# A two-layer hybrid mixer trunk: transposes moved from TensorE to VectorE and DMA, latent weights in full chunks, the gelu's cubic off GpSimd

### What is the reference?

```python
def hybrid_layer(x, ...):
    h = rmsnorm(x, pre_g)
    pr = split_columns(jnp.einsum('bsd,de->bse', h, w_in))     # mixers' columns + 4 merge gates
    ya = gmlp_branch(gelu(u), gelu(v), ...) * silu(a_z)
    yb = mla_branch(...) * silu(b_z)      # latent attention: q = rmsnorm(c_q) @ w_uq, kv = rmsnorm(c_kv) @ w_ukv
    yc = dsa_branch(...) * silu(c_z)      # indexer, top-k keys
    yd = swa_sink_branch(...) * silu(d_z) # banded attention of 8 heads with sinks
    gates = sigmoid(pr['gate'])
    merged = sum(gates[b] * (y_b @ w_branch[b]) for b in range(4))
    return x + rmsnorm(merged @ w_out, post_g)
```

### What was edited?

Six parts:

- The latent weights are laid out on the host with all columns without rotary positions first. They come in 5 full chunks instead of 8 smaller ones. The columns of q and k without rotary positions are computed already turned (`turned_chunk`: weights as the left operand, 256 positions as columns), so their 16 transposes per layer on TensorE are left out.
- The banded probabilities (`pt0`, `pt1`; 8 and 16 transposes per layer) are turned by VectorE in blocks and DMA, into the same `probT`. Their use moves to the gate groups 8 and 10.
- The first three quarters of the merged tile (`mt0` to `mt2`, 24 transposes per layer) are turned in the same way; the last quarter stays with TensorE.
- The loads of the residual are issued one by one in gate groups 12 to 15 instead of after them.
- Some roundings (`splits`) of ScalarE stand between the parts of a softmax instead of behind it.
- The argument of the gelu's tanh is made by ScalarE (Square) and VectorE (one pass), not by three passes on GpSimd.

```diff
-LATENT = 8
+LATENT = 5
...
-            if LATENT0 <= j < LATENT0 + LATENT // 2:
-                return KC, B_HEADS * QW // 2
-            if LATENT0 + LATENT // 2 <= j < LATENT0 + LATENT:
-                return 1, B_HEADS * KVW // 2
+            if j == LATENT0 + 2:
+                return BKT, B_HEADS * B_ROPE
+            if LATENT0 <= j < LATENT0 + LATENT:
+                return KC, B_HEADS * B_NOPE
...
+                if GATE0 + 15 * CG + 8 <= j < GATE0 + 15 * CG + 8 + 8:
+                    sp.wait_ge(dve_s.sem, dve_s.at(l, "mt2"))
+                    move(m2_turned, m2_blocks, j - (GATE0 + 15 * CG + 8), m2_moved)
+                if GATE0 + 7 * CG + 9 <= j < GATE0 + 7 * CG + 9 + 8:
+                    sp.wait_ge(dve_s.sem, dve_s.at(l, "pt0"))
+                    move(p0_turned, p0_blocks, j - (GATE0 + 7 * CG + 9), p0_moved)
+                if GATE0 + 9 * CG + 7 <= j < GATE0 + 9 * CG + 7 + 8:
+                    sp.wait_ge(dve_s.sem, dve_s.at(l, "pt1"))
+                    sp.wait_ge(pe_s.sem, pe_s.at(l, "D6a"))
+                    move(p1_turned, p1_blocks, j - (GATE0 + 9 * CG + 7), p1_moved)
...
+                            n, rest = divmod(j - (GATE0 + 12 * CG + 5), 5)
+                            if rest == 0 and 0 <= n < NG:
+                                sp.wait_ge(dve_s.sem, dve_s.at(l, "yD"))
+                                if l > 0:
+                                    sp.wait_ge(x_stored, l * (NG * 16))
+                                load_residual(sp, out if l > 0 else x, n)
...
-                link(pool.tensor_tensor(gelu_arg, uv, uv, ALU.mult))
-                pool.sem_inc(pool_waited, 1)
-                link(pool.tensor_scalar(gelu_arg, gelu_arg, GELU_C, 1.0, ALU.mult, ALU.add))
-                pool.tensor_tensor(gelu_arg, gelu_arg, uv, ALU.mult).then_inc(*pool_s.did("gelu"))
...
+                act.activation(gelu_arg, uv, ACT.Square).then_inc(*act_s.did("gsq"))
...
-                splits(l, j, j + 4)
+                for t in range(TT):
+                    splits(l, j + t, j + t + 1)
+                    dve.wait_ge(act_s.sem, act_s.at(l, "gsq"))
+                    last = dve.scalar_tensor_tensor(out=gelu_arg[:, t], in0=gelu_arg[:, t], scalar=1.0 / GELU_C, in1=uv[:, t],
+                                                    op0=ALU.add, op1=ALU.mult)
+                last.then_inc(*dve_s.did("garg"))
+                splits(l, j + 2, j + 4)
...
+            def merged_hi(l, n, moved, src, seen):
+                act.wait_ge(moved, l * 256 + 256)
+                act.wait_ge(mm_done, l * CHUNKS + seen + 1 + SLOTS)
+                for i in range(2):
+                    k = 4 * n + 2 * i
+                    last = act.activation(lhs[:, 0, k:k + 2].rearrange("p k s -> p (k s)"), src[:, i], ACT.Copy)
+                last.then_inc(*act_s.did(f"M{n}"))
...
-                splits(l, j, j + 2)
+                splits(l, j, j + 3)
+                merged_hi(l, 2, m2_moved, m2_turned, GATE0 + (GATES - 1) * CG + 5)
+                splits(l, j + 3, j + 5)
...
+                        if G > 12:
+                            dve.wait_ge(dve_drained, l * DRAINS + DR_GATE + G + PAIRS)
+                            blocks_turned((m0_blocks, m1_blocks, m2_blocks)[G - 13],
+                                          wide[:, :, (G - 13) * NW:(G - 12) * NW]).then_inc(*dve_s.did(f"mt{G - 13}"))
...
+                def turned_chunk(j, left, k0, nk, b0, first, last):
+                    lo_seen(pe, l, j)
+                    wh, wl = (wslot(w, slot_of(l, j), (nk, B_HEADS * B_NOPE)) for w in (w_hi, w_lo))
+                    for k in range(nk):
+                        hi, lo = (left[:, i, k0 + k] for i in range(2))
+                        for h in range(B_HEADS):
+                            d = slice(h * B_NOPE, (h + 1) * B_NOPE)
+                            o = bank(b0 + h // 2, (h % 2) * SEQ, SEQ)
+                            a, z = first and k == 0 and h % 2 == 0, last and k == nk - 1
+                            pe.matmul(o, wh[:, k, d], hi, start=a, stop=False, skip_group_check=True)
+                            pe.matmul(o, wl[:, k, d], hi, start=False, stop=False, skip_group_check=True)
+                            mm = pe.matmul(o, wh[:, k, d], lo, start=False, stop=z, skip_group_check=True)
+                    mm.then_inc(mm_done, 1)
+                turned_chunk(j, yT[:, 0], 0, KC, 2, True, False)
+                turned_chunk(j + 1, yT[:, 0], KC, KC, 2, False, True)
+                chunk(l, j + 2, j + 2, yT[:, 0], 0, BKT, B_HEADS * B_ROPE, 0, True, True)
+                turned_chunk(j + 3, yT[:, 1], 0, KC, 2, True, True)
+                chunk(l, j + 4, j + 4, yT[:, 1], 0, KC, B_HEADS * B_V, 0, True, True)
...
-                    if G == 7:
-                        seen(act_s, "D2")
-                        turn_prob(0, D_HEADS, 4, 0).then_inc(*pe_s.did("D4"))
...
-                    if G == 9:
-                        seen(act_s, "D5")
-                        seen(dve_s, "D5")
+                    if G == 10:
+                        seen(dve_s, "zr1")
+                        seen(dve_s, "D6a")
+                        pe.wait_ge(p1_moved, l * 256 + 256)
                         weigh_turned(1, 4).then_inc(*pe_s.did("D6b"))
...
                     if G == 8:
-                        seen(act_s, "D3")
-                        turn_prob(1, D_HEADS, 4, 0).then_inc(*pe_s.did("D5"))
+                        seen(act_s, "D3")
+                        pe.wait_ge(p0_moved, l * 256 + 256)
+                        weigh_turned(0, 6).then_inc(*pe_s.did("D6a"))
...
-                    if G == GATES - 1:
-                        turn_heads(4, wide, 8).then_inc(*pe_s.did("M0"))
...
-                turn_heads(4, wide[:, :, 2 * NW:3 * NW], 4).then_inc(*pe_s.did("M1"))
+                seen(dve_s, "M1")
```

More of the change, by code:

```diff
@@ L67 @@
 POOL_LO = [GATE0 + 2 * CG + 6, GATE0 + 2 * CG + 8, GATE0 + 3 * CG, GATE0 + 3 * CG + 2, GATE0 + 3 * CG + 5]
-assert MW * MG == MIX and CHUNKS % SLOTS == 0 and LATENT0 % SLOTS == 0 and MW % 2 == 0
+assert MW * MG == MIX and MW % 2 == 0
 LAT_GROUPS = 4
@@ L81 @@
              "C1", "C2", "C3", "C4", "C5", "C6", "C7",
[L82 to L86, removed]
+             "D2", "D3", "D6a", "D6b", "M3", "out3"])
+ACT_STEPS = (["ss", "gsq", "gelu", "zA", "B1", "zB", "yA", "B3k", "B3q", "B4", "zC", "B5", "zD",
+              "C1", "yB", "C2", "C3", "C4", "C5", "C6", "yC", "D2", "D3", "zT0", "zT1", "yD",
+              "M0", "M1", "M2", "M3"] + [f"sq{n}{t}" for n in range(4) for t in range(2)])
+DVE_STEPS = (["rn", "garg", "A1", "gelu", "vn", "zA", "Bn", "A2", "yAt", "B1", "yA", "zB", "ikn", "B4max",
               "B5", "B6", "yBt", "zC", "zD", "C1", "yB", "C3", "sel0", "C4", "sel1", "C5max", "dt", "C6", "C7", "yCt",
-              "yC", "D2max", "zr0", "D4", "D6a", "D3max", "zr1", "D5", "D6b", "yD", "M0", "M1", "M2"] +
+              "yC", "D2max", "zr0", "pt0", "D3max", "zr1", "pt1", "D6a", "D6b", "yD", "mt0", "mt1", "mt2", "M0", "M1", "M2", "M3"] +
              [f"og{n}" for n in range(3)])
-POOL_STEPS = ["gelu", "kr", "q", "c", "d"]
+POOL_STEPS = ["kr", "q", "c", "d"]
 HEADS = [f"hT{b}" for b in range(8)]
@@ L177, in trunk @@
         d_moved = sem("d_moved")
+        m0_moved = sem("m0_moved")
+        m1_moved = sem("m1_moved")
+        m2_moved = sem("m2_moved")
+        p0_moved = sem("p0_moved")
+        p1_moved = sem("p1_moved")
         first_x, first_loaded, first_hi, warm = sem("first_x"), sem("first_loaded"), sem("first_hi"), sem("warm")
@@ L196, in part @@
             return proj[:, t, COL[name]:COL[name] + w]
+        uv = proj[:, :, 0:2 * BW]
         gelu_arg = wide[:, :, 0:2 * BW]
-        lat_q = wide[:, :, 0:B_HEADS * QW]
-        lat_kv = wide[:, :, 768:768 + B_HEADS * KVW]
+        lat_q = wide[:, :, 0:B_HEADS * B_ROPE]
+        lat_v = wide[:, :, 768:768 + B_HEADS * B_V]
         q_rope = wide[:, :, 1792:2048]
@@ L246, in wslot @@
             nk, n = shape
-            return buf[:, slot].rearrange("p (k n) -> p k n", k=KC)[:, 0:nk, 0:n]
+            return buf[:, slot].rearrange("p (k n) -> p k n", k=max(nk, KC))[:, 0:nk, 0:n]
         def gcol(l, k):
@@ L281, in trunk @@
         d_blocks, d_turned = in_rows(proj[:, 1, 0:1536]), in_rows(rows(0, 6).rearrange("p k s -> p (k s)"))
+        m0_blocks, m0_turned = in_rows(proj[:, 1, 0:1024]), in_rows(proj[:, 0, 2048:3072])
+        m1_blocks, m1_turned = in_rows(proj[:, 1, 1024:2048]), in_rows(proj[:, 0, 3072:4096])
+        m2_blocks, m2_turned = in_rows(proj[:, 1, 2048:3072]), in_rows(proj[:, 0, 4096:5120])
+        p0_blocks, p0_turned = in_rows(proj[:, 1, 0:1024]), in_rows(probT[:, 0:1024])
+        p1_blocks, p1_turned = in_rows(proj[:, 1, 0:2048]), in_rows(probT)
         block = ctx.enter_context(nc.Block())
@@ L311, in moves, with load @@
                     move(d_turned, d_blocks, j - (GATE0 + 4 * CG + 11), d_moved)
-            def load(l, j, slot, src):
```

(155 more changed lines are left out.)

80 lines of the change are left out of this document (26 added, 54 removed).

### Where does the old version spend its time?

The page is one execution under the profiler, slowest core; times in us unless marked ns, Lnnn a source line. Parts: engine busy times, 40 slices in busy tenths (PEclk is TensorE's granted clock), DMA queues, the critical chain, the costliest instruction groups (busy, mean ns, idle before and its releaser), DMA issues.

```text
span 1699.2 us, 20030 instructions
## 1 busy us (share of the span) xinstructions
PE 1684.0 (99%) x7846; PEld 1399.5 (82%) x7846; DVE 1045.5 (62%) x1310; ACT 777.2 (46%) x1002; POOL 202.3 (12%) x229
## 2 busy tenths in 40 slices
PE   9999999999999999999999999999999999999997
PEld 7888888888888888888788888888888888888886
DVE  6568566667665655455574695656775655455555
ACT  6444444454444444444364434444444444444442
POOL 1020128420000000000010200293200000000000
PEclk9999999999999999999999999999999999999999
DMA  9765675655865766666576657647559656666663
GB/s 333 219 188 182 178 211 159 186 164 174 212 185 157 224 195 188 198 211 209 173 240 195 187 166 196 206 149 197 152 183 216 186 169 207 196 193 195 217 202 133
DMA packets 206462, 328.32 MB, mean 193 GB/s; under 512 B 49248, under 2 KB 100704, under 8 KB 206112
## 3 DMA queue, kind: packets, MB, share of 16 engines
q1 hardware_dynamic: 204352, 320.26, 63.2%
q0 software_dynamic: 1728, 6.50, 1.4%
q10 hardware_dynamic: 288, 0.28, 0.1%
HBM read 318.07 MB, written 4.19 MB: 190 GB/s over the span
## 4 chain that ended last, share of the span: by engine, by line
PE 94%; DVE 4%; ACT 2%; issue 0%; DMA 0%; SPq 0%; ACTq 0%; DVEq 0%
PE ps L1457 30%; PE ps L1459 29%; PE ps L1458 29%; DVE w_lo L876 2%; PE ps L1473 2%; PE ps L1501 1%; ACT w_hi L544 1%; ACT area L574 1%; PE ps L1524 1%; DVE wide L991 0%; DVE mx L953 0%; PE ps L1699 0%; PE ps L1537 0%; DMA raw<-in_w_in_dram 0%; PE ps L1598 0%
## 5 line engine op out<-in xcount | busy, mean ns | idle before, releaser
L876 DVE TENSOR_TENSOR w_lo<-raw,w_hi 128x1024 fp32r<-128x1024 f32 (+1 forms) x581 | 730.5, 1268 | 599.6 <-ACT w_hi L544 598.0
L544 ACT ACTIVATE w_hi<-raw 128x1024 fp32r<-128x1024 f32 (+2 forms) x591 | 615.5, 1049 | 811.8 <-PE ps L1459 734.6
L1457 PE MATMUL ps<-w_hi,lhs 128*128 128x512 f32 (+1 forms) x2024 | 790.3, 390 | 4.0 <-DVE w_lo L876 2.0
L1459 PE MATMUL ps<-w_hi,lhs 128*128 128x512 f32 (+1 forms) x2024 | 785.0, 388 | 0.0
L1458 PE MATMUL ps<-w_lo,lhs 128*128 128x512 f32 (+1 forms) x2024 | 784.9, 388 | 0.0
L1457 PEld LDWEIGHTS ps<-w_hi,lhs 128*128 128x128 f32 x2024 | 379.9, 188 | 85.7 <-issue 5.8
L1459 PEld LDWEIGHTS ps<-w_hi,lhs 128*128 128x128 f32 x2024 | 379.9, 188 | 77.0
L1458 PEld LDWEIGHTS ps<-w_lo,lhs 128*128 128x128 f32 x2024 | 380.1, 188 | 74.7
L1457 PE MATMUL ps<-w_hi,yT 128*128 128x512 f32 (+1 forms) x304 | 116.7, 384 | 0.0
L1459 PE MATMUL ps<-w_hi,yT 128*128 128x512 f32 (+1 forms) x304 | 116.6, 383 | 0.0
L1458 PE MATMUL ps<-w_lo,yT 128*128 128x512 f32 (+1 forms) x304 | 116.5, 383 | 0.0
(11 more groups left out here) (185 smaller groups left out, 783.2 us busy)
## 6 DMA issues: line engine op xcount, KB each, us to landing
raw<-in_w_in_dram SPq DMA_DIRECT2D x256, 512.0 KB, 4.4
raw<-in_w_in_dram SPq DMA_DIRECT2D x191, 502.0 KB, 4.5
raw<-in_w_branch_dram SPq DMA_DIRECT2D x64, 512.0 KB, 4.0
raw<-in_w_out_dram SPq DMA_DIRECT2D x64, 512.0 KB, 4.6
area<-area SPq DMA_DIRECT2D x96, 32.0 KB, 3.5
raw<-in_b_w_uq_dram SPq DMA_DIRECT2D x8, 384.0 KB, 3.4
wide<-in_x_dram SPq DMA_DIRECT2D x4, 512.0 KB, 8.0
raw<-in_b_w_ukv_dram SPq DMA_DIRECT2D x8, 256.0 KB, 2.7
```

Of the source, the lines that this page charges most:

```text
L544: act.activation(wslot(w_hi, s, n), wslot(raw, s, n), ACT.Copy).then_inc(hi_done, 1)
L876: dve.tensor_tensor(wslot(w_lo, s, n), wslot(raw, s, n), wslot(w_hi, s, n).bitcast(F32), ALU.subtract).then_inc(lo_done, 1)
L1457: pe.matmul(o, hi, wh[:, k], start=a, stop=False)
L1459: mm = pe.matmul(o, lo, wh[:, k], start=False, stop=z)
```

### How long did it take before?

| what | before |
|---|---|
| time, median of 3 | 1700.69 us |
| profiled execution: its time / its span | 1700.96 / 1699.2 us |
| TensorE busy | 1684.0 us (99%), granted clock 0.998 |
| VectorE busy | 1045.5 us (62%) |
| ScalarE busy | 777.2 us (46%) |
| GpSimd busy | 202.3 us (12%) |
| DMA | 328.32 MB, mean 193 GB/s |

### What did the forecast say?

TensorE, busy 99% of the span, was taken to bound the kernel: 1700.7 - 14.0 (transposes) + 1 (latent steps) - 2 (stalls) + 2.5 (new waits) = about 1688 us, between 1683 and 1695.

### What happened to the run time?

New time over old: 0.991, so faster.

The kernel takes 1685.87 us after the change (median, 1684.45 to 1687.13) against 1700.87 us before (four runs each; 1700.69 was the median of the first three): a ratio of 0.991 (95% interval 0.9898 to 0.9922), 15.0 us less. The profiled execution took 1687.09 us with a span of 1685.3 us, so the two profiles, 13.9 us apart in span, show a little less than the medians do. Of the four executions after, two lie near 1684.5 us and two near 1687.1 us, so the median stands between two pairs, and the profiled execution is one of the longer pair.

What follows compares the result with a forecast made beforehand.

Steps and rivals of the forecast that it cites:

- The transposes free 14.0 us at 0.109 us each: On TensorE: 128 transposes in two layers (latent heads, banded probabilities, merged tile) go, 0.109 us each, removing 14.0 us.
- The latent projections cost about 1 us more by their steps: TensorE's latent work per layer goes from 13.8 to 14.2 us, with 0.12 us estimated at 256 columns; about +1 us in all.
- Waits give back 2 us: Small TensorE stalls behind VectorE's splits (cubic off GpSimd) and behind the short latent chunks shrink: -2 us.
- the two places that the prediction named: Stalls behind the splits on VectorE beside GpSimd's cubic, and behind the short latent chunks; together -2 us.
- The prediction's reading of the splits as 2.9 us each: Splits on VectorE took 2.9 us each (5 in 14.59 us) and should come back to about 1.3 us.
- New waits cost 2.5 us, at the second probabilities and at the third merged tile: Late last pieces may make TensorE wait at the tenth gate group's start and early in the output projection: +2.5 us.
- The sum, 1688 us with 1683 to 1695: Whole kernel: 1700.7 - 14.0 + 1 - 2 + 2.5 = about 1688 us; 0.79 for faster.
- The way to the slower side: 256-column matmuls step at 0.17 us (+10 us), both new waits reach 3 us per layer (+12 us): about 1706 us; slower 0.04.

### Why was the prediction right?

The main cause is TensorE's own work: the change takes 128 transposes of 128 x 128 from an engine that is busy 99% of the span. Put back as idle transposes of constants (16 in each of the last four gate groups of a layer), with everything else left as after the change, they brought the kernel from 1685.87 to 1699.91 us, which is the time before within 0.1% (ratio 0.9995, 0.9986 to 1.0004). The executions of both kernels scatter by about 3 us; their profiled spans, 1685.3 and 1699.2 us, are 13.9 us apart. Point by point:

- *The transposes free 14.0 us at 0.109 us each.* Right: the idle ones cost 14.0 us between medians, 0.110 us each. The record of one lasts 273 ns; in a row they start 0.11 us apart, and only that counts. The Trainium skill ("TensorE: Matmul & The Clock Gate", part 4 on the transpose mode) states about 275 ns for a bf16 one in a kernel. The f32 records here are as long. As a price for each of 128 it would have given 35 us by estimate, and the run with idle ones shows 14.0.
- *The latent projections cost about 1 us more by their steps, 0.12 us at 256 columns as an estimate.* Right: the step is 0.12 us, and the matmuls of a layer take about 0.4 us more. The gap behind them went, though: before, the last one started at 217.87 us and the next group's first at 218.75 us, 0.66 us over the step. So the stage came out 0.2 us shorter in each layer (14.46 to 14.26 us), and the gap belongs to the next point.
- *Waits give back 2 us.* Right in kind, somewhat too small. Three long steps of each layer went: the one behind the latent chunks (0.66 us over the usual step), the one behind the splits that GpSimd slowed (at 109.33 us, 0.58 instead of 0.22 us), and the one behind the first softmax of the latent attention (at 281.65 us, 0.61 instead of 0.22 us). The steps right behind them were long too. With these it is about 0.7, 0.5 and 0.5 us a layer, 3.4 us in all; the two places that the prediction named gave 2.4 of it, the softmax was not among them. That fuller latent chunks and moved roundings ended their two was not tested by undoing either alone. The prediction's reading of the splits as 2.9 us each was wrong: it is the mean of three stretched ones (2.91 to 5.62 us) and two of 1.19 us. They were worth little: with the cubic alone back on GpSimd, three splits in a layer again took 2.91 to 5.61 us, and the kernel took 1686.67 us, 0.8 us more, which is within the scatter of the executions; the steps of TensorE that it made long cost 0.9 us. The Trainium skill ("GPSIMD Engine Reference", section 1 on specifications) says that GpSimd shares its SBUF interfaces with VectorE, and that VectorE's instructions with two SBUF inputs contend for them. The split reads two, and the trace agrees: 1.21 us alone, 2.91 to 5.62 us beside a pass of GpSimd.
- *New waits cost 2.5 us, at the second probabilities and at the third merged tile.* Right in place, and near in size. In the profile after, TensorE waited 0.46 and 1.37 us in the two layers for the probabilities' last piece and 0.60 us in layer 0 for a split that stood behind the merged tile's pieces. Measured by steps, against the same matmuls of the kernel with the pieces sent earlier, where both waits are missing, that is 2.2 and 0.6 us, 2.8 us together. Sending the probabilities' pieces three loads earlier made the kernel 1.8 us faster by the medians (1684.03 us). The size is not steady: in the profiles of three more kernels that leave these pieces as they are, the recorded waits for them sum to 1.1, 1.2 and 2.2 us, and the one at the merged tile ranges from none to 0.15 us in the two of them that keep its new route.
- *The sum, 1688 us with 1683 to 1695.* The time was 1685.87 us, 2 us lower: the long steps that went were worth 3.4 and not 2 us, and the median lies 1.2 us below the profiled execution (1687.09 us) to which the terms below belong. The terms by steps, -14.0 + 0.9 - 3.4 + 2.2 + 0.6, make -13.7 us beside 13.9 us between the two profiled spans; the first matmul that waited for a split started 0.2 us earlier at the kernel's beginning. The 15.0 us between the medians hold one thing more: the executions after lie between 1684.45 and 1687.13 us, and the profiled one was among the longest. With the pieces sent earlier all lay between 1683.72 and 1684.35 us, which suggests that the waits for late pieces made that spread; it was seen in few executions only.
- *The way to the slower side.* Neither part came: the 256-column matmuls did not step at 0.17 us, and no new recorded wait was longer than 1.4 us. The 1706 us of that case do not follow from its own terms, which give 1707 to 1708 us if the two waits of 3 us stand in place of the 2.5 us, and 1710 us if they are added to the 1688.

Undoing one part agrees with the count: with the merged tile's 48 transposes alone back on TensorE the kernel took 1690.64 us, 4.8 us more, where 48 x 0.109 is 5.2 us. In the profiled spans the kernels with and without these 48 are 3.9 us apart, which is about 5.2 us less the waits that also went (the 0.60 us at the merged tile, and 1.2 instead of 1.8 us at the probabilities).

The banded probabilities and the latent heads were not put back one by one, so their shares (48 and 32 transposes) are taken from the count and not measured by themselves. The residual's earlier loads were not undone alone either.

### What carries over to other kernels?

Where one engine is busy 99% of the span, count what the change takes from that engine, price it by the step between starts in a row, and let waits be small terms with a sign; the sum of that engine's recorded waits (6.1 us here) bounds roughly what anything else can give. Moving transposes to engines that are not the bottleneck paid here where the result had enough lead: a piece that is sent along with a load is sent only when that load's slot is free, so its lead is that of the load. An engine whose instructions take two to five times as long for 12 us need not cost more than half a microsecond when the engine behind it has several chunks in store.

### What was not expected?

- A 64 KB piece of the second probabilities took 6.32 us from issue to landing on the path that held TensorE up, while such pieces take 4.8 us in the median and the 32 KB pieces about 3.4 us.
- 128-byte pieces cost the weights almost nothing: the packets under 512 B went from 49,248 to 100,864, and a 512 KB weight load lands 4.5 us after its issue for the gate columns, beside 4.4 us before (4.3 beside 4.0 us for the branch weights).
- The second step of the new route weighed more than the first. The Trainium skill ("VectorE: DVE Perf Modes", section on the three transpose paths) says that VectorE turns only within blocks of 32 x 32, so a whole tile needs a second step. Here that is DMA: eight rounds of pieces for each tile, and it was these pieces, not the transposes on VectorE (0.69 us for 128 x 512), that TensorE had to wait for at the probabilities.
